# Differential attention with the first two query blocks in batches of heads, and other places for its loads

### What is the reference?

```python
def diff_attn_core(q, k, v, q_pos, k_pos, lam):
    b, tq = q.shape[:2]
    tk = k.shape[1]
    s = jnp.einsum("bqhd,bkhd->bhqk", q, k).astype(F32) * (DA_QK ** -0.5)
    s = jnp.where(k_pos[None, :] <= q_pos[:, None], s, -jnp.inf)
    p = jax.nn.softmax(s, axis=-1).reshape(b, DA_HEADS, 2, tq, tk)
    w = p[:, :, 0] - lam * p[:, :, 1]
    return jnp.einsum("bhqk,bkhd->bqhd", w.astype(v.dtype), v)
```

### What was edited?

- The four heads of query block 0 become one step and those of block 1 two steps of two heads; blocks 2 to 7 keep one head a step. There are 27 steps instead of 32, and steps 0 to 10 instead of 0 to 15 run with scores two steps ahead. New step n from 3 on is old step n + 5.
- A batched step has its own columns for maxima and sums, and its maps are scaled and subtracted with three wide operations.
- The fills lie in steps 2 to 24, four in three steps up to step 22, then two each in steps 23 and 24. The first piece of the samples' softmax is done before step 0, the second and third in steps 0 and 1.
- The last of the 30 units has no group of key pages, the one before it has two. Rotated keys and queries are loaded back ahead of these two groups of pages, instead of behind all.
- POOL issues its 20 operand tiles one after each of the transposes 3 to 22, instead of all at the start.
- Two buffers of probabilities change places; sums of squares of blocks 0 and 1 go to another PSUM bank.

```diff
-GROUPS_OF = [0 if n == 0 else 2 if n in (15, 20, 26) else 1 for n in range(UNITS)]
+GROUPS_OF = [0 if n in (0, UNITS - 1) else 2 if n in (15, 20, 26, UNITS - 2) else 1 for n in range(UNITS)]
...
-        STEPS = 8 * HP
-        FILL_STEP = [s for s in range(HP, STEPS - 2) for _ in range(2 if s in (17, 19, 22, 25, 26, 28) else 1)]
+        BATCHES = [(0, range(0, 4)), (1, range(0, 2)), (1, range(2, 4))] + [(q, range(h, h + 1)) for q in range(2, 8) for h in range(HP)]
+        STEPS = len(BATCHES)
+        FIRST = 3 + 2 * HP
+        FILL_STEP = [2 + 3 * b + k for b in range(NS - 1) for k in (0, 1, 1, 2)] + [23, 23, 24, 24]
+
+        def heads_to(step):
+
+            return sum(len(BATCHES[n][1]) for n in range(step))
+
+        def opens_block(step):
+
+            return step > 0 and BATCHES[step][1][0] == 0
+
+        def softmax_columns(step):
+
+            n, at = 2 * len(BATCHES[step][1]), step % 2
+            if n == 2:
+                return [small[:, a:a + 2] for a in (16 + 4 * at, 18 + 4 * at, 28 + 2 * at, 24 + 2 * at)]
+            return [sm[:, a:a + n] for a in range(424 + 32 * at, 456 + 32 * at, 8)]
...
-        FIRST = 4 * HP
...
-        def score_at(step, m):
-
-            return m * 512 + step % 2 * 1024 if step < FIRST else m * 1024
+        def score_at(step, m, i=0):
+
+            heads = len(BATCHES[step][1])
+            return (m * heads + i) * (512 // heads) + step % 2 * 1024 if step < FIRST else m * 1024
...
+                if n == UNITS:
+                    sp.wait_ge(*ev.at("prep_stored", 4 * 16 * HP))
+                    sp.dma_start(Kr, k_save.rearrange("h p n -> p h n")).then_inc(ev["k_back"], 16)
+                    sp.dma_start(Q, q_save.rearrange("h p n -> p h n")).then_inc(ev["q_back"], 16)
                 for f in groups_of(n - 2):
                     if f >= 2:
                         sp.wait_ge(*ev.at(f"k_used{f % 2}", f // 2))
                     for j in range(4):
                         cache_page(kring[:, f % 2, j, :], ck, slice(4 * f + j, 4 * f + j + 1), f"key_pages{f % 2}")
 
-            sp.wait_ge(*ev.at("prep_stored", 4 * 16 * HP))
-            sp.dma_start(Kr, k_save.rearrange("h p n -> p h n")).then_inc(ev["k_back"], 16)
-            sp.dma_start(Q, q_save.rearrange("h p n -> p h n")).then_inc(ev["q_back"], 16)
...
-            for dst, src, done in ((KKn, kk_save, "kk_back"), (Bf, b_save, "b_back"), (Kf, kp_save, "kp_back"),
-                                   (Rf, r_save, "r_back"), (Vf, v_save, "v_back")):
+            for i, (dst, src, done) in enumerate(((KKn, kk_save, "kk_back"), (Bf, b_save, "b_back"), (Kf, kp_save, "kp_back"),
+                                                  (Rf, r_save, "r_back"), (Vf, v_save, "v_back"))):
                 for h in range(HP):
+                    pool.wait_ge(*ev.at("w_trans_lo", i * HP + h + 3))
                     pool.dma_start(dst[:, h, :], src[h]).then_inc(ev[done], 16)
...
             def probs(step):
-                s, n = step % 2, (step // HP + 1) * P
+                s, (qi, group) = (step + 1) % 2, BATCHES[step]
+                n, (shift, total, _, _) = (qi + 1) * P, softmax_columns(step)
                 if step >= FIRST:
                     act.wait_ge(*ev.at("o_done", step - 1))
                 elif step >= 2:
                     act.wait_ge(*ev.at("w_trans_lo", step - 1))
                 for m in range(2):
-                    act.wait_ge(*ev.at("neg_max", 2 * step + m + 1))
-                    b = score_at(step, m)
-                    sc.activation(pr[:, s, m, 0:n], PSf[:, b:b + n], ACT.Exp,
-                                  bias=small[:, 16 + 4 * s + m:17 + 4 * s + m], scale=SCALE,
-                                  accum_out=small[:, 18 + 4 * s + m:19 + 4 * s + m]).then_inc(ev["probs_made"], 1)
+                    for i in range(len(group)):
+                        k, b = m * len(group) + i, score_at(step, m, i)
+                        act.wait_ge(*ev.at("neg_max", 2 * heads_to(step) + k + 1))
+                        sc.activation(pr[:, s, m, i * n:(i + 1) * n], PSf[:, b:b + n], ACT.Exp, bias=shift[:, k:k + 1], scale=SCALE,
+                                      accum_out=total[:, k:k + 1]).then_inc(ev["probs_made"], 1)
...
+                if step == 0:
+                    sample_exp()
...
-                sc.activation(Q[:, step % HP, qi * P:(qi + 1) * P], PS[:, 6, 0:P], ACT.Copy)
-                if step and step % HP == 0:
-                    sc.activation(rmix[:, (qi - 1) * P:qi * P], PS[:, 6, P:2 * P], ACT.Copy, scale=1.0 / P).then_inc(ev["o_rows"], 1)
+                out = PS[:, 6, 0:len(group) * P]
+                sc.activation(Q[:, group[0]:group[-1] + 1, qi * P:(qi + 1) * P], out.rearrange("p (h n) -> p h n", n=P), ACT.Copy)
+                if opens_block(step):
+                    sums = PS[:, 5, 0:P] if qi < 3 else PS[:, 6, P:2 * P]
+                    sc.activation(rmix[:, (qi - 1) * P:qi * P], sums, ACT.Copy, scale=1.0 / P).then_inc(ev["o_rows"], 1)
                 if step == STEPS - 1:
                     sc.activation(rmix[0:96, qi * P:NP], PS[0:96, 6, P:2 * P], ACT.Copy, scale=1.0 / P)
-                sc.activation(osq, PS[:, 6, 0:P], ACT.Square).then_inc(ev["o_moved"], 1)
-                if step == 0:
-                    sample_exp()
...
             def maxima(step):
-                qi, s = step // HP, step % 2
-                n = (qi + 1) * P
+                qi, group = BATCHES[step]
+                n, both, (shift, _, _, tops) = (qi + 1) * P, 2 * len(group), softmax_columns(step)
                 dve.wait_ge(*ev.at("scores_done", step + 1))
-                for a, k in ((0, 2),) if qi < 4 else ((0, 1), (1, 1)):
+                for a, k in ((0, both),) if step < FIRST else ((0, 1), (1, 1)):
                     b = score_at(step, 0)
-                    scores = PSf[:, b:b + 1024].rearrange("p (m n) -> p m n", m=2)[:, :, 0:n] if step < FIRST else \
+                    scores = PSf[:, b:b + 1024].rearrange("p (m n) -> p m n", m=both)[:, :, 0:n] if step < FIRST else \
                         PSf[:, 0:2048].rearrange("p (m n) -> p m n", m=2)[:, a:a + k, 0:n]
                     if step < FIRST:
                         diag = scores[:, :, qi * P:n]
                         in_turn(v.tensor_tensor(diag, diag, K("causal").unsqueeze(1).broadcast_to([P, k, P]), ALU.add))
-                    top = small[:, 24 + 2 * s + a:24 + 2 * s + a + k]
+                    top = tops[:, a:a + k]
                     in_turn(v.tensor_reduce(top, scores, AX, ALU.max))
-                    in_turn(v.tensor_scalar(small[:, 16 + 4 * s + a:16 + 4 * s + a + k], top, -SCALE, None, ALU.mult)
+                    in_turn(v.tensor_scalar(shift[:, a:a + k], top, -SCALE, None, ALU.mult)
                             .then_inc(ev["neg_max"], k))
             def o_inverse(qi):
 
 
             maxima(0)
             maxima(1)
+            sample_softmax(0)
             for step in range(STEPS):
-                qi, s = step // HP, step % 2
-                n = (qi + 1) * P
-                dve.wait_ge(*ev.at("probs_made", 2 * step + 2))
-                inv = small[:, 28 + 2 * s:30 + 2 * s]
-                in_turn(v.reciprocal(inv, small[:, 18 + 4 * s:20 + 4 * s]))
-                in_turn(v.tensor_tensor(inv[:, 1:2], inv[:, 1:2], small[:, 3:4], ALU.mult))
-                p2 = pr[:, s, 1, 0:n]
-                in_turn(v.tensor_scalar(p2, p2, inv[:, 1:2], None, ALU.mult))
-                p1 = pr[:, s, 0, 0:n]
-                in_turn(v.scalar_tensor_tensor(p1, p1, inv[:, 0:1], p2, ALU.mult, ALU.subtract).then_inc(ev["w_ready"], 1))
+                s, (qi, group) = (step + 1) % 2, BATCHES[step]
+                k, n, (_, total, inv, _) = len(group), (qi + 1) * P, softmax_columns(step)
+                dve.wait_ge(*ev.at("probs_made", 2 * heads_to(step + 1)))
+                in_turn(v.reciprocal(inv, total))
+                in_turn(v.tensor_scalar(inv[:, k:2 * k], inv[:, k:2 * k], small[:, 3:4], None, ALU.mult))
+                if k > 1:
+                    p1, p2 = [pr[:, s, m, 0:k * n].rearrange("p (h n) -> p h n", h=k) for m in range(2)]
+                    for m, p in ((1, p2), (0, p1)):
+                        in_turn(v.tensor_tensor(p, p, bc(inv[:, m * k:(m + 1) * k].unsqueeze(2), n), ALU.mult))
+                    in_turn(v.tensor_tensor(p1, p1, p2, ALU.subtract).then_inc(ev["w_ready"], 1))
+                else:
+                    p2 = pr[:, s, 1, 0:n]
+                    in_turn(v.tensor_scalar(p2, p2, inv[:, 1:2], None, ALU.mult))
+                    p1 = pr[:, s, 0, 0:n]
+                    in_turn(v.scalar_tensor_tensor(p1, p1, inv[:, 0:1], p2, ALU.mult, ALU.subtract).then_inc(ev["w_ready"], 1))
                 if step + 2 < FIRST:
                     maxima(step + 2)
                 if FIRST <= step + 1 < STEPS:
                     maxima(step + 1)
-                if step < 3:
-                    sample_softmax(step)
+                if step < 2:
```

(86 more changed lines are left out.)

### What does the profiler show before the change?

How to read it: one execution, slowest core, us unless ns; L and a number is a source line. 1 busy time by engine, 2 the same in 40 slices (tenths; PEclk the granted TensorE clock), 3 DMA queues, 4 the chain that set the end, 5 groups by cost and what they waited for, 6 DMA issues and landing times.

```text
span 2706.7 us, 55163 instructions
## 1 busy us (share of the span) xinstructions
PE 2597.7 (96%) x22570; PEld 2463.5 (91%) x22570; DVE 1700.8 (63%) x2054; ACT 804.5 (30%) x1321; POOL 593.5 (22%) x534
## 2 busy tenths in 40 slices
PE   7999999999999999998788999979999999999998
PEld 7999999999999999998355899869999999999998
DVE  5877777422484588677766777575487777663223
ACT  6333333111211222332444232221343333331012
POOL 2333332100010232111101655220023333320000
PEclk8999999999999999999799999879999999999999
DMA  5233332751323545667975101043323333236411
GB/s 196 74 116 98 111 106 64 273 181 55 102 94 106 157 142 173 218 203 252 319 212 162 30 26 31 18 147 109 125 75 110 106 98 111 74 107 208 148 48 71
DMA packets 293399, 342.14 MB, mean 126 GB/s; under 512 B 22324, under 2 KB 217744, under 8 KB 293024
## 3 DMA queue, kind: packets, MB, share of 16 engines
q1 hardware_dynamic: 252960, 189.42, 23.6%
q0 software_dynamic: 40000, 149.17, 15.3%
q10 hardware_dynamic: 192, 0.07, 0.0%
HBM read 254.32 MB, written 84.28 MB: 125 GB/s over the span
## 4 chain that ended last, share of the span: by engine, by line
PE 87%; DVE 8%; DMA 1%; ACT 1%; issue 1%; DVEq 0%; SPq 0%; POOL 0%; ACTq 0%
PE ps L2360 43%; PE ps L2488 29%; PE ps L2726 1%; PE ps L2688 1%; PE ps L2646 1%; PE ps L2741 1%; PE ps L2405 1%; PE ps L2746 1%; PE ps L2623 1%; DMA w_stage<-in_ffn_up 1%; PE ps L2580 1%; PE ps L2773 1%; PE ps L2781 1%; ACT w_trans L1422 1%; PE ps L2671 1%
## 5 line engine op out<-in xcount | busy, mean ns | idle before, releaser
L2360 PE MATMUL ps<-h,w_hi 128*128 128x344 f32 x2112 | 506.4, 324 | 0.0
L2360 PEld LDWEIGHTS ps<-h,w_hi 128*128 128x128 f32 x2112 | 362.1, 188 | 17.4 <-issue 16.7
L2360 PE MATMUL ps<-h,w_lo 128*128 128x344 f32 x1056 | 337.2, 319 | 0.0
L1747 DVE SCALAR_TENSOR_TENSOR x_res<-ps,x_res 128x1032 f32<-128x1032 f32 x48 | 59.2, 1233 | 321.0 <-PE ps L2360 321.0
L2488 PE MATMUL ps<-t,w_hi 128*128 128x258 f32 x1408 | 257.4, 284 | 1.0 <-DVE tmp L1689 0.5
L1166 ACT ACTIVATE w_hi<-w_stage 128x512 fp32r<-128x512 f32 x252 | 157.6, 627 | 317.8 <-PE ps L2488 288.5
L2488 PE MATMUL ps<-t_one,w_hi 128*128 128x258 f32 x1280 | 234.4, 285 | 3.1 <-issue 2.5
L2488 PEld LDWEIGHTS ps<-t,w_hi 128*128 128x128 f32 x1408 | 218.2, 190 | 1.5 <-issue 0.7
L1689 DVE TENSOR_TENSOR tmp<-tmp,ps 128x516 f32<-128x516 f32 x210 | 145.4, 692 | 108.4 <-PE ps L2488 95.3
L1658 DVE TENSOR_TENSOR w_lo<-w_stage,w_hi 128x512 fp32r<-128x512 f32 x252 | 192.0, 762 | 22.7 <-ACT w_hi L1166 0.4
L2488 PEld LDWEIGHTS ps<-t_one,w_hi 128*128 128x128 f32 x1280 | 199.2, 191 | 3.5 <-issue 3.5
(11 more groups left out here) (545 smaller groups left out, 6168.0 us busy)
## 6 DMA issues: line engine op xcount, KB each, us to landing
w_stage<-in_ffn_up SPq DMA_DIRECT2D x176, 256.0 KB, 3.0
key_ring<-in_cache_k SPq DMA_DIRECT2D x128, 256.0 KB, 3.1
value_ring<-in_cache_v SPq DMA_DIRECT2D x88, 256.0 KB, 3.0
w_stage<-in_w_in SPq DMA_DIRECT2D x84, 256.0 KB, 3.3
w_stage<-in_ffn_down SPq DMA_DIRECT2D x80, 256.0 KB, 3.3
g_save<-g_ring POOLq DMA_DIRECT2D x32, 516.0 KB, 4.8
g_save<-g_kept POOLq DMA_DIRECT2D x32, 516.0 KB, 4.6
x_res<-x_save POOLq DMA_DIRECT2D x6, 2064.0 KB, 9.8
```

Source lines behind the costliest of these rows:

```text
L1747: in_turn(v.scalar_tensor_tensor(ch3(xm), dense[s], 0.5, ch3(xm), ALU.mult, ALU.add) .then_inc(ev[f"psum_free{s}"], 1))
L2360: last = mm(dense[s][:, j], w[w0][:, k0 + k, :], column(r, k, slice(j * CH, (j + 1) * CH)), start=(k == 0 and n == 0), stop=(k == nk - 1 a ...
```

### How fast was the old version?

| | |
|---|---|
| time, median of 3 runs | 2707.53 us (2705.37 to 2708.22) |
| the profiled execution: time, span of the profile | 2708.39 us, 2706.7 us |
| PE, DVE, ACT, POOL busy, share of the span | 96%, 63%, 30%, 22% |
| PE, idle before a transpose, waiting for DVE's weights, 1276 to 1490 us | 17.0 us |
| PE busy of 12.0 us, 1276 to 1288 us; granted clock | 2.39 us; 0.67 |
| PE busy of 20.0 us, 1288 to 1308 us; granted clock | 10.41 us; 0.50 |
| PE busy of 40.0 us, 1390 to 1430 us; granted clock | 35.69 us; 1.00 |
| DMA share and GB/s, 1288 to 1308 us | 0.97, 364 |
| DMA share and GB/s, 1390 to 1430 us | 0.72, 209 |

### Did it help?

The kernel needs nearly the same time, 0.36% more.

The kernel after takes 2715.98 us (median of 8 runs, 2713.79 to 2719.08), the kernel before 2707.44 us in the same rounds. The ratio is 1.0036, with a 95% interval of 1.0026 to 1.0045: some 9 us slower, where 11 us faster was forecast. The profiled execution took 2716.13 us, its span is 2714.5 us.

What follows compares the result with a forecast made beforehand. Bounds were a chain of small operations in the first eight steps, then a nearly full PE. Of 20 us won, some 8 go to value pages, leaving 12 to 13, less 1 to 2 for key pages: 2696.5 us, range 2689 to 2704.

Steps and rivals of the forecast that it cites:

- The sum: The prediction's count along the chain after the last unit: 20 us won, some 8 lost, 1 to 2 taken off.
- key pages that would now land behind queries and keys: Before attention, in the load queue: later key pages were to cost 1 to 2 us.
- a gain of the 6 us that PE had waited for its queries: At attention's start: the chain started 6 us late because queries came back behind the last key pages.
- 20 us were to be won there: First attention steps: output of new step 2 due at about 1306 us, where old step 7 stood at 1326.8.
- the terms of the sum: DVE's work in the first steps: about 8 us masks and maxima, 7.5 weights, 8 samples' softmax, 2 block 2's first maxima.
- take back 8 us: Value pages up to new step 9: SyncE's issues were to cost some 8 us, leaving 12 to 13 won.
- forecast for 1307 us: First use of a value-page group: the fourth group was to be issued then, instead of at 1314.5 us.
- forecast for 1345: New step 9, needing group 10: its pages were to land about 1345 us, against 1338 without that wait.
- operand tiles and value pages got in each other's way: Risk case: at 5.5 us a group, the last group comes 10 us later and the kernel takes 2718 us.
- What was taken as untouched: From block 2 on, PE nearly full with the same work; later steps outlast their groups' issues and keep the gain.

Runs made afterwards that it cites:

- the kernel with slower fills: Kernel after with loads in the old order and fills spread: one in each of steps 2 to 11, then rarely two, two in steps 19 to 24; 2701.94 us, ratio 0.9990.

### Why was the prediction wrong?

The forecast was 2696.5 us, 11 us faster; measured was a ratio of 1.0036, 2715.98 us. The main cause is the new order of two loads. The rotated keys and queries, 2064 KB each, were put ahead of the last eight key pages of the cache in SyncE's queue. Those pages then landed 13.7 us after their issue instead of 3.2, DVE stood idle for 11.6 us, and the last projection unit was evicted at 1287.5 us instead of 1276.4. Put into the kernel before and alone, this order made it 0.35% slower (9.5 us); taken out of the kernel after, it left 0.09%, with an interval of 0.9999 to 1.0018. At the end of attention, where all kernels have done equal work, the kernel after is 9.7 us behind the kernel before; 6.6 of these go with the old order of loads, and 3.1 stay.

- The sum took off 1 to 2 us for key pages that would now land behind queries and keys. This step failed: it was the term that turned the sign. The first masks came at 1291.0 us, where the count had them at about 1279.6, 11.4 us late. The order of the queue was in the diff, and two loads of 2064 KB at the 406 to 420 GB/s that the trace before shows from 1274 to 1286 us are 10 us of transfer (an estimate from these rows), ahead of pages that DVE needed within 7. The sum treated the loads as a gain of the 6 us that PE had waited for its queries. It did not ask what would wait in their place.
- The first eight steps become three, and 20 us were to be won there. Right in kind, too large. From the first masks to the output of the third batch the kernel after took 30.2 us, counted were 26.4. DVE's own part took 27.7 us where the terms of the sum add up to 25.5; 1.0 us of it was idle time for the samples' maximum, which GpSimd reduces over the partitions. The transposes, ACT's copy and PE's way to the output took 2.4 us more, where the sum left less than 1. With the loads in the old order the third batch's weights left PSUM 38.2 us behind the last unit, against 46.7 us for the eight steps before: 8.5 us ahead. Not all of this is won, since three fills that the kernel before had done by then (4.0 us of PE, two of them at full and one at half clock) still stood ahead. Some of the rest is the queries. In the traces with the old order of loads PE waits for them 6.0 to 8.8 us behind the last unit, whatever DVE does.
- Value pages, issued at 4.4 us a group through a ring of three, were to take back 8 us. The mechanism and the pace were right: from the issue of the fourth group to the fill that the eighth of them allows, 38.2 us were forecast and 39.5 came. But the clock of this pace starts at the first fill. That was forecast for 1307 us, and the next issue came at 1325.6: 11.4 us from the late start, 3.8 from the batches, 3.4 from the way from that output to the issue, which took 4.4 us where 1 was forecast (the output's product 2.0, the fill 1.7, in part at half clock, the hand-over to SyncE 0.7). The step that was forecast for 1345 gave its output at 1366.3, 7.9 us later than in the kernel before. The medians of the two kernels are 8.5 us apart, the two profiled spans 7.8.
- So the batches were worth nothing as built. With the loads in the old order their lead of 8.5 us became a lag of 1.9 us five steps later and of 3.1 us at the last step, while PE waited 7.1 us for value pages that four fills in three steps asked for. With one fill a step there, the lead was 10.7 us five steps later, with three fills fewer done than in the kernel before, and 2.5 us at the last step, where the work is equal; this kernel ran at a ratio of 0.9990. With the operand tiles at the start as well it ran at 0.9974, 7 us faster than before. The gain shows once the pages keep up. It belongs to the batches, the earlier softmax and the new steps of the fills together.
- It was to end slower if operand tiles and value pages got in each other's way. They did (pages landed in 4.2 instead of 3.0 us), but loading the tiles at the start again gave back only some 2.4 us, a ratio of 1.0027 against 1.0036. It was not the cause.
- What was taken as untouched was: the projection before and the steps from block 4 on run at the same pace in both traces, 8.3 us apart at the first step of block 4 and 9.6 at the last.

Open is how the 7 us of the fastest kernel divide between fewer steps, the samples' softmax begun earlier and the fills in other steps; no kernel had one without the others. The kernel before with the new fills alone wasn't run, nor were the exchanged buffers of probabilities and the other PSUM bank taken back alone. A ring of value pages that two queues fill wasn't tried.

### What carries over to other kernels?

A load moved ahead in a queue is a load of the others moved back: divide its bytes by the rate of that stretch, and look for who waits on what now stands behind it, also where that engine seemed to have room. When a chain of compute is shortened, the stream beside it must be able to follow: here its pace was that of the issuing queue (1.1 us a page, with pages landing 3 us or 4 us after their issue), and it starts when the first slot of its ring comes free. A sum of gains along a chain holds only as far as all of them hang on the same start; test the start first, since here an error of 11.4 us there passed into everything behind it. When two schedules are compared at a mark in the middle, count the work that each has done by then.

### What did the runs show of the hardware?

- SyncE took 1.09 us for each page whose address it reads from the page table (twelve pages from 1325.63 to 1338.75 us, kernel after). The pace was the same in the kernel before (twelve from 1314.54 to 1327.68 us). Pages of 1316 to 1400 us landed 4.2 us after their issue with operand tiles between them and 3.0 us with the tiles at the start, and the pace stayed: the queue's instructions, not the transfers, set it. In the trace of the kernel after, a chain of waits led through SyncE's queue alone from 1324.9 to 1342.0 us.
- A late page can cost more than its wait. Behind a wait of 4.33 us, in a stretch of 20 us in which PE was busy for 11.6, the eight matmuls of a fill took 1.89 us instead of 1.04, and the granted clock of 1344 to 1358 us was 0.76, between the levels of 0.50 and 1.00. The length of the wait alone doesn't tell: behind the four other waits of that kernel (0.63 to 2.59 us) a fill took 1.04 us, and so it did behind a wait of 3.16 us in the kernel with slower fills.
- Sixteen full DMA engines ahead of the fills (378 GB/s from 1276 to 1330 us, kernel before) did no more harm than the same bytes spread over the fills: with tiles at the start both pairs of kernels were faster, 1.0027 against 1.0036 and 0.9974 against 0.9990, with intervals that overlap each time. The likely reason, argued and not shown, is that no engine waited for a page in the first stretch.
